# The first head's queries split by token halves, with the first 128 tokens ahead

### Which function is being tuned?

```python
def peer_ffn(h, w_query, sub_keys, u_emb, v_emb):
    ...
        q = (hc @ w_query).reshape(B, T_CHUNK, PEER_HEADS, 2, PEER_DKEY // 2)
        s = jnp.einsum('bthpd,hpnd->bthpn', q, sub_keys).astype(jnp.float32)
        s_top, i_top = lax.top_k(s, PEER_TOPK)
        cand = (s_top[..., 0, :, None] + s_top[..., 1, None, :]).reshape(B, T_CHUNK, PEER_HEADS, PEER_TOPK * PEER_TOPK)
        cand_idx = (i_top[..., 0, :, None] * PEER_NKEYS + i_top[..., 1, None, :]).reshape(cand.shape)
        g_s, pos = lax.top_k(cand, PEER_TOPK)
        e_idx = jnp.take_along_axis(cand_idx, pos, axis=-1)
        g = jax.nn.softmax(g_s, axis=-1)
        u = u_emb[e_idx]
        act = jax.nn.gelu(jnp.einsum('btd,bthkd->bthk', hc, u).astype(jnp.float32), approximate=False)
        return jnp.einsum('bthk,bthkd->btd', (g * act).astype(h.dtype), v_emb[e_idx])
```

### What was edited?

The raw product of the first head's queries is made in two halves: first tokens 0 to 127 with the shift columns (130 columns, `first_pair(0, ...)`), later tokens 128 to 255 into another PSUM bank. VectorE finishes the first tokens' queries first, makes seven of sixteen half-width pieces of `hp`, searches the first eight experts, and only then makes the other nine pieces and the second tokens' queries. TensorE's `query(2)` waits for those. ScalarE takes the first exponential between the copies of query tiles 2 and 3. The gather into buffer 8 waits for query tile 3, that into buffer 9 for tile 5, and the third lot of gathers waits for the second tokens' queries. ScalarE also writes the scaled input with the shift columns between the halves.

```diff
                 ve.tensor_tensor(s8[:, 0, :], s8[:, 0, :], s8[:, kt, :], ALU.add).then_inc(s_sum, 1)
             V.wait_ge(*r_root["ffn"])
             root = rr[:, norms.index("ffn") % 2, :]
-            for kt in range(8):
-                V.wait_ge(*xa_done["ffn", kt])
-                hp_done.then_inc(ve.scalar_tensor_tensor(out=hp[:, kt, :], in0=root, scalar=M[:, 2, 24 + kt:25 + kt],
-                                                         in1=xa["ffn"][:, kt, 0:256], op0=ALU.mult, op1=ALU.add), kt)
-            V.wait_ge(s_rt, 1)
-            ve.reciprocal(rt[:], ps[1][:, 0:4]).then_inc(s_rtd, 1)
-            for n in range(2):
+
+            def first_queries(n):
                 c = slice(128 * n, 128 * n + 128)
                 for d, name in enumerate(raw_names("ffn")):
                     if n == 0:
                         shift_share("ffn", d)
                         V.wait_ge(*shifted["ffn", d])
+                    elif d == 0:
+                        V.wait_ge(*dense[raw_names("ffn")[1]])
                     ins = ve.scalar_tensor_tensor(out=pq[:, d, c], in0=root[:, c], scalar=shifts["ffn"][:, d:d + 1],
-                                                  in1=raw_bank[d][:, c], op0=ALU.mult, op1=ALU.add)
+                                                  in1=(ps[0][:, 128 * d:128 * d + 128] if n else raw_bank[d][:, 0:128]), op0=ALU.mult, op1=ALU.add)
                     if n:
                         out_v.then_inc(ins, name)
                     else:
                         ins.then_inc(s_pq, 1)
+
+            def h_by_root(n, kts):
+                c = slice(128 * n, 128 * n + 128)
+                for kt in kts:
+                    V.wait_ge(*xa_done["ffn", kt])
+                    hp_done.then_inc(ve.scalar_tensor_tensor(out=hp[:, kt, c], in0=root[:, c], scalar=M[:, 2, 24 + kt:25 + kt],
+                                                             in1=xa_first[kt][:, n, :], op0=ALU.mult, op1=ALU.add), (n, kt))
+
+            first_queries(0)
+            V.wait_ge(s_rt, 1)
+            ve.reciprocal(rt[:], ps[1][:, 0:4]).then_inc(s_rtd, 1)
+            h_by_root(0, range(7))
 
 
             def best16(vals, idx, src, work):
...
 
             route = route_steps()
             V.wait_ge(s_const, 5)
-            for i in range(5):
+            next(route)
+            h_by_root(0, range(7, 8))
+            h_by_root(1, range(8))
+            first_queries(1)
+            for i in range(4):
                 next(route)
             for l in range(128):
                 dot(l)
...
             key_scores(0, (0,))
             turned(0)
             turned(1)
+            query(2)
+            chosen(0)
+            query(3)
             key_scores(0, (1,))
-            query(2)
-            query(3)
             key_scores(1)
-            chosen(0)
             query(4)
             query(5)
             turned(2)
...
                         G.wait_ge(s_eu8, 2 if g else 1)
                     else:
                         G.wait_ge(s_eu, 8 * n + h + 1)
+                    if row_of[g] in (8, 9) and row_prev[g] is None:
+                        G.wait_ge(*dense[used[W0 + 2 * row_of[g] - 13]])
                     if row_prev[g] is not None:
                         G.wait_ge(s_mix, row_prev[g] + 1)
                     sm, _ = row_in(g)
...
             G.wait_ge(s_mod, NM)
             gather(0)
             gather(1)
+            G.wait_ge(*out_v[raw_names("ffn")[1]])
             gather(2)
             for l in range(3, 128):
-                if l == 4:
-                    G.wait_ge(*dense[used[W0 + 5]])
                 if l == G1 // 2:
                     G.wait_ge(*dense[used[-1]])
                 gather(l)
...
                         if kt == 7:
                             dense.then_inc(mm, name)
 
+            def first_pair(n, kts):
+                c = slice(130 * n, 130 * n + (128 if n else 130))
+                for kt in kts:
+                    T.wait_ge(*xa_done["ffn", kt])
+                    for d in range(2):
+                        o = ps[0][:, 128 * d:128 * d + 128] if n else raw_bank[d][:, 0:130]
+                        mm = te.matmul(o, unit_src(W0 + d)[:, kt * 128:kt * 128 + 128], xa["ffn"][:, kt, c],
+                                       start=(kt == 0 and not n * d), stop=(kt == 7), skip_group_check=bool(n))
+                        if kt == 7:
+                            dense.then_inc(mm, ("wq", 0, d, 0) if n else ("wq", 0, d, 0, "first tokens"))
+
             def raw_rows(n):
 
                 names, i = raw_names(n), raw_at[n]
                 for d in range(2):
                     T.wait_ge(*unit_in(i + d))
+                if n == "ffn":
+                    first_pair(0, range(6))
+                    mean_of_sum(n)
+                    first_pair(0, range(6, 8))
+                    T.wait_ge(*r_root[n])
+                    for t in range(2):
+                        mm = te.matmul(ps[1][:, 2 * t:2 * t + 2], rr[0:1, norms.index(n) % 2, 128 * t:128 * t + 128],
+                                       ones[0:1, 0:2], start=True, stop=True)
+                    mm.then_inc(s_rt, 1)
+                    first_pair(1, range(2))
+                    return
                 for kt in range(8):
                     T.wait_ge(*xa_done[n, kt])
                     for d in range(2):
...
                                        start=(kt == 0), stop=(kt == 7))
                         if kt == 7:
                             dense.then_inc(mm, names[d])
-                    if kt == (2 if n == "ffn" else 1):
+                    if kt == 1:
                         mean_of_sum(n)
-                    if kt == 5 and n == "ffn":
-                        T.wait_ge(*r_root[n])
-                        for t in range(2):
-                            mm = te.matmul(ps[1][:, 2 * t:2 * t + 2], rr[0:1, norms.index(n) % 2, 128 * t:128 * t + 128],
-                                           ones[0:1, 0:2], start=True, stop=True)
-                        mm.then_inc(s_rt, 1)
 
             def toks_unit(w, b, u, outs, last=True):
                     i = first[w, b] + u
...
             for u in range(4):
                 out2_rows(1, u)
 
-            def key_scores(h):
-                for n in range(2):
+            def key_scores(h, halves=(0, 1)):
+                for n in halves:
                     if h == n == 0:
                         T.wait_ge(s_pq, 2)
                     for k in range(2) if h or n else ():
...
                 T.wait_ge(*unit_in(W0 + k))
                 T.wait_ge(*empty(row_tiles[row_at[name] - 2]))
                 for kt in range(8):
-                    T.wait_ge(*hp_done[kt])
+                    T.wait_ge(*hp_done[1, kt])
                     mm = te.matmul(row_bank(name)[:, 0:256], unit_src(W0 + k)[:, kt * 128:kt * 128 + 128], hp[:, kt, :],
                                    start=(kt == 0), stop=(kt == 7))
                 dense.then_inc(mm, name)
...
                     T.wait_ge(s_hn, t - 1)
                 for k in range(4):
                     c, kt = slice(t // 2 * 128, t // 2 * 128 + 128), 4 * (t % 2) + k
-                    T.wait_ge(*hp_done[kt])
+                    T.wait_ge(*hp_done[t // 2, kt])
                     mm = te.transpose(ps[6 + t % 2][:, k * 128:k * 128 + 128], hp[:, kt, c], ident[:])
                 mm.then_inc(s_hnp, 1)
 
             T.wait_ge(s_sub, 16)
             raw_rows("ffn")
+            key_scores(0, (0,))
+            first_pair(1, range(2, 8))
             turn_h(0)
             turn_h(1)
-            key_scores(0)
+            T.wait_ge(*empty(("wq", 0, 1, 0)))
             T.wait_ge(s_rtd, 1)
             query(2)
             query(3)
+            key_scores(0, (1,))
             key_scores(1)
             query(4)
             query(5)
...
```

More of the change, by code:

```diff
@@ L222, in program @@
               for n, at in (("mlp0", 2048), ("conv", 5104), ("mlp1", 2048), ("b2", 2048), ("ffn", 2048))}
+        xa_first = [HID[:, 2048 + 258 * k:2308 + 258 * k].rearrange("p (n t) -> p n t", n=2)[:, :, 0:128] for k in range(8)]
         a_of = {"mlp0": 1, "conv": 2, "mlp1": 3, "b2": 3, "ffn": 5}
@@ L249, in program @@
                 row_tiles += [("gmix", 0), ("gmix", 1)]
+            if name == "wq" and (b, u) == (0, 0):
+                dense_names += [("wq", 0, d, 0, "first tokens") for d in range(2)]
             dense_names += new
@@ L354, in program @@
         s_sig, s_sum = sem("act_first_gate"), sem("dve_last_squares")
-        hp_done = Steps(sem("dve_h_by_root"), range(8))
+        hp_done = Steps(sem("dve_h_by_root"), [(n, k) for n in range(2) for k in range(8)])
         s_rt, s_rtd, s_pq = sem("pe_root_turned"), sem("dve_rstd_of_tokens"), sem("dve_first_queries")
@@ L576, in shift_columns @@
             def shift_columns(n, b):
-                affined.then_inc(ve.tensor_copy(xa[n][:, :, 256:258], b.unsqueeze(2).broadcast_to([128, 8, 2])), (n, "b"))
```

(13 more changed lines are left out.)

### What does the profiler show before the change?

The page is one execution under the profiler, slowest core; times in us unless marked ns, Lnnn a source line. Parts: engine busy times, 40 slices in busy tenths (PEclk is TensorE's granted clock), DMA queues, the critical chain, the costliest instruction groups (busy, mean ns, idle before and its releaser), DMA issues.

```text
span 1520.7 us, 20247 instructions
## 1 busy us (share of the span) xinstructions
PE 1374.4 (90%) x7310; PEld 1006.7 (66%) x7310; DVE 1188.6 (78%) x2402; ACT 720.7 (47%) x1636; POOL 341.6 (22%) x312
## 2 busy tenths in 40 slices
PE   8999999999999999999999999998787687877776
PEld 3878899999897999999888855444332232322222
DVE  6977888887998689897787787778877777767645
ACT  4555565456476755556354444333433343333322
POOL 1100100001000100003001354444644354434440
PEclk9999999999999999999999999999999899999999
DMA  9764369998530489994433699999999999999995
GB/s 388 316 243 161 144 224 357 361 351 312 208 126 1 167 330 369 349 343 160 167 111 139 238 422 422 420 422 421 420 422 421 422 421 421 422 422 421 422 421 243
DMA packets 66341, 477.12 MB, mean 314 GB/s; under 512 B 7361, under 2 KB 7361, under 8 KB 9153
## 3 DMA queue, kind: packets, MB, share of 16 engines
q0 software_dynamic: 36864, 268.45, 42.5%
q1 hardware_dynamic: 29376, 207.37, 36.5%
q10 hardware_dynamic: 2, 0.01, 0.0%
HBM read 474.75 MB, written 1.05 MB: 313 GB/s over the span
## 4 chain that ended last, share of the span: by engine, by line
PE 52%; DMA 30%; DVE 10%; ACT 4%; issue 2%; POOL 1%; ACTq 0%; DVEq 0%; POOLq 0%
DMA ring<-in_uv,crow 11%; DMA row_x<-in_uv,crow 9%; PE ps L2344 7%; PE ps L1896 5%; PE ps L1897 5%; PE ps L1898 5%; DMA HID<-in_uv,crow 5%; PE ps L2213 3%; DMA ring<-in_um 3%; PE ps L2216 3%; PE ps L2215 3%; PE ps L2240 3%; PE ps L2357 2%; DVE WB L537 2%; PE ps L1929 2%
## 5 line engine op out<-in xcount | busy, mean ns | idle before, releaser
L537 DVE TENSOR_TENSOR WB<-ring,WB 128x1024 fp32r<-128x1024 f32 x208 | 256.0, 1233 | 46.7 <-ACT WB L1366 44.6
L1366 ACT ACTIVATE WB<-ring 128x1024 fp32r<-128x1024 f32 x208 | 218.5, 1052 | 120.4 <-PE ps L2216 87.0
L1896 PE MATMUL ps<-hH,WB 128*128 128x256 f32 x752 | 216.1, 287 | 5.3 <-DVE WB L537 3.3
L2344 PE MATMUL ps<-ring,P 128*128 128x512 f32 x376 | 175.1, 611 | 46.0 <-ACT P L1727 46.0
L1898 PE MATMUL ps<-hH,WB 128*128 128x256 f32 x752 | 213.4, 284 | 0.0
L1897 PE MATMUL ps<-hL,WB 128*128 128x256 f32 x752 | 213.3, 284 | 0.0
L1717 ACT ACTIVATE On<-On 128x2 f32<-128x2 f32 x126 | 25.6, 203 | 358.7 <-DVE On L1282 358.6
L522 DVE CUSTOM_DVE_ANT_0 ring<-ring,crow,cols 128x1024 f32<-128x1024 f32 x128 | 163.7, 1281 | 20.0 <-DMA ring<-in_um 19.8
L2344 PEld LDWEIGHTS ps<-ring,P 128*128 128x128 f32 x376 | 69.7, 193 | 149.3 <-ACT P L1727 77.2
L1282 DVE CUSTOM_DVE_ANT_0 ring<-ring,cT 128x1024 f32<-128x1024 f32 x94 | 114.5, 1225 | 62.9 <-DMA ring<-in_uv,crow 62.2
L1896 PEld LDWEIGHTS ps<-hH,WB 128*128 128x128 f32 x752 | 144.7, 192 | 7.9 <-DVE WB L537 4.3
(11 more groups left out here) (353 smaller groups left out, 2899.1 us busy)
## 6 DMA issues: line engine op xcount, KB each, us to landing
ring<-in_stream SPq DMA_DIRECT2D x112, 1024.0 KB, 6.1
ring<-in_um SPq DMA_DIRECT2D x66, 1024.0 KB, 7.5
ring<-in_wm SPq DMA_DIRECT2D x4, 1024.0 KB, 12.8
bias<-in_bias SPq DMA_DIRECT2D x2, 2048.0 KB, 15.4
HID<-in_um SPq DMA_DIRECT2D x4, 512.0 KB, 18.3
row_h<-in_stream SPq DMA_DIRECT2D x2, 1024.0 KB, 8.0
ring<-in_uv,crow POOLq DMA_INDIRECT x94, 27.5
xT<-in_xT SPq DMA_DIRECT2D x1, 1024.0 KB, 8.9
```

What stands on the lines that cost most here:

```text
L537: ve.tensor_tensor(unit_dst(j, 1), unit_src(j), f(unit_dst(j, 0)), ALU.subtract).then_inc(s_lo, 1)
L1366: se.activation(unit_dst(j, 0), unit_src(j), ACT.Copy).then_inc(s_hi, 1)
L1896: te.matmul(o, wh[:, c], hi[:, kt, :], start=(kt == 0), stop=False)
L2344: mm = te.matmul(ps[4 + 2 * n + q][:, :], diag[:, g % 8, :], row_ap[row_of[g]][:, 1024 + q * 512:1536 + q * 512], start=(g % 128 == 0), st ...
```

### How fast was the old version?

| what | value |
|---|---|
| median of three executions | 1522.34 us (1521.53 to 1522.73) |
| profiled execution, its span | 1522.05 us, 1520.7 us |
| TensorE / VectorE / ScalarE / GpSimd busy | 90 / 78 / 47 / 22% |
| gathers moved by the software queue | 268.45 MB |
| first gather's issue starts, second one's | 861.12 us, 863.05 us |
| first eight experts' indices all written | 862.78 us |
| first head's search for sixteen done, weights of its gates | 872.11 us |
| gathers into buffers 8 and 9 issued | 874.15 us, 875.50 us |

### What happened to the run time?

The edit hardly moved the run time (+0.17%).

The kernel with the change takes 1524.32 us (median; 1521.96 to 1528.24), against 1522.08 us before in the same comparison: ratio 1.0017, 95% interval 1.0010 to 1.0023. So it is slower, by about 2.6 us as the ratio has it, within the predicted range and within 0.2% at the median. The profiled execution took 1525.14 us, its span 1523.8 us.

The account below looks back on a forecast made before the run. The last stage was taken as bound by gathers filling the DMA engines; -2.1 us (earlier start) + 2.5 (dry stream) + 0.5 (ramp) gave about +0.9 us, so 1523.2 us, with 1520.3 to 1526.0 us held 8 times in 10.

Parts of the forecast that it names:

- A full stream sets the end: Last stage: gathers fill the DMA engines at 421 GB/s from about 863 us, so the end follows the stream's start.
- The first gather moves up by 2.1 us: Start of the gather stream: narrower query matmuls let the search begin near 856.4 instead of 858.50 us, gathers about 2.1 us sooner.
- Query tile 2 starts near 863.8 us, and the first mix 21.5 us behind it: TensorE: tile 2 waits for VectorE, starting near 863.8 instead of 858.25 us; first mix moves from 879.77 to about 885.4 us.
- 2 to 3 us dry and a ramp of 0.5 us: Gather stream: ten gathers run out before the first refill's data flows, costing 2 to 3 us; the ramp adds 0.5 us.
- The way to the other side: If query tile 2 came some 3 us sooner than reckoned: no dry stretch, the whole 2.1 us kept, 1520.2 us.
- The ninth gather and the exponential: Ninth gather and ScalarE's first exponential, both earlier: they only keep the queue full until the first refill; no separate gain given.

### Why the forecast came out right, and where its terms were off

"After 9.5 us" and the like are counted here from the start of the raw products, the first head's query products with which the stage begins; times such as 888 us are counted from the start of the span.

**The main cause.** The gathers fill the DMA engines at 421 GB/s almost to the end, so the end moves with the start of that stream, and with every hole in it. The change starts it sooner and then lets it run dry: query tiles 2 and 3 on TensorE wait for VectorE's work that now stands behind the search, so the first mix, with which TensorE frees the first of ten buffers, comes 5.9 us later (after 37.5 against 31.6 us). Of this 4.0 us are the later start of query tile 2, and 1.9 us lie behind it, where TensorE ran the two tiles in part at half clock. From 888 to 892 us the stream moved 104 GB/s instead of 422, a loss of 3.0 us, and 0.8 us more in the ramp behind it. With nothing of the change but a first mix that nine more stand-in matmuls (products that nothing uses) make late, the kernel before showed the same hole and took 1525.03 us against 1521.39. With VectorE's old order of work put back in the change, it took 1521.45 us against the same 1521.39: the loss was gone.

**A full stream sets the end: right.** The forecast had the last stage bound by the gathers. The rate from 920 to 1480 us is 421 GB/s before and after, and the hole was never recovered, neither in the change nor with the late mix alone.

**The first gather moves up by 2.1 us: mis-sized.** It came 3.4 us sooner (after 9.5 against 12.9 us). The search began after 6.9 us where the forecast's times put it at 8.2: twelve matmuls of 130 columns took 2.84 us, 0.24 us each and not the estimated 0.27, so the products ended after 4.2 us instead of 4.8, and the search followed 2.7 us behind them instead of 3.4. But not all of it reached the stream. From 7 to 30 us behind the start of the raw products the DMA engines moved 318 GB/s where they had moved 281, which puts the stream only 2.0 us ahead (37 x 23 / 421), by luck close to the forecast's 2.1. The last half unit of query weights (0.52 MB, 1.25 us at 421 GB/s) is fetched once the first query tiles are done; it was issued at 856.55 us before and had landed ahead of the gathers, while in the change it was issued at 858.67 us, landed 3.6 us later, and shared the engines with the first gathers, issued from 859.20 us on. The ten gathers had run out 29.3 us behind the first issue (859.20 to about 888.5 us), but after 28.1 us in the kernel before with the late mix (860.77 to about 888.9), where the fetch came ahead. That difference, 1.2 us, is about the fetch's own time. With VectorE's old order in the change the fetch was ahead of the gathers again, and there the first gather's 0.6 us arrived whole: the stream stood 0.7 us ahead, counted in the same way. No run took the fetch away alone, so its part is argued and not shown.

The Trainium skill, in "DMA: Bandwidth & Descriptors", section "SWDGE vs HWDGE vs iDMA", says that a DMA engine takes turns between the queues that feed it. The 1.2 us agree with that.

**Query tile 2 starts near 863.8 us, and the first mix 21.5 us behind it: the sum right by luck, both terms off.** Tile 2 started after 14.1 us where the forecast's times put it at 15.6, sooner like the search ahead of it. From there to the mix it took 23.4 us, as tiles 2 and 3 took 8.86 us instead of 7.07; so the mix came after 37.5 us where 37.2 was forecast. The granted clock was 0.50 from 865 to 867 us, which is the lower level, 1.2 GHz, after TensorE had waited 1.81 and 2.28 us with one transpose between. That the clock might fall had not entered the forecast, which took TensorE's time to the mix from the kernel before. With four stand-in matmuls in these waits the clock stayed at 1.0, the two tiles took 7.17 us, and the kernel took 1521.72 us, the time before (ratio 1.0002): by the medians nearly all of the change's 1.0017 hung on these waits, though the two intervals (1.0010 to 1.0023, and 0.9993 to 1.0011) just touch.

The Trainium skill, in "TensorE: Matmul & The Clock Gate", section "HAM oscillation — how this bites in real kernels", says that an idle gap between bursts drops the clock and lets the next burst start slow. The traces agree: 0.50 behind the waits here, and 0.50 again when, with the waits filled and the stand-ins ahead of the first mix left out, that mix followed 3.28 us of idleness.

**2 to 3 us dry and a ramp of 0.5 us: right in kind, a little small.** 3.0 and 0.8 us were measured. The sum with the measured terms is -3.4 + 1.2 + 3.0 + 0.8 = +1.6 us, and the end of the span, counted from the raw products, moved from 672.5 to 674.1 us, by 1.6. The forecast of +0.9 us came that near in part by luck: too small a gain of the first gather stood against the unforeseen cost of the fetch and too small a loss.

The measured ratio stands for +2.6 us (1.5 to 3.5), nearly three times the forecast's +0.9; the 1.6 us lie at the low end of that interval, and whether the change costs more than these terms stays open. The other 1.5 us of the profiles' difference of 3.1 us are no part of this sum: they are there long before the stage, as a weight transfer issued at 668.24 us before is issued at 669.74 us in the profile after. The raw products began between 847.8 and 851.2 us in the six profiled executions, and none of the six kernels differs in the matmuls ahead of them.

**The way to the other side: not open as it was put.** The forecast named a query tile 2 that starts 3 us sooner as the way to keep the whole gain. With VectorE's old order in the change, tile 2 started 4.2 us sooner (after 9.9 us), but the search and the first gather went back with it (12.4 us), and the kernel took the time before: with these orders VectorE does either the search or the work for tile 2 first.

**The ninth gather and the exponential: as forecast, without weight.** The gather into buffer 8 was issued at 873.41 us, when the engines were full (426 GB/s in each of the stretches from 870 to 882 us) and stayed so to 888 us. It wasn't tried alone. In the change ScalarE's exponential ahead of the copy of query tile 3 held nothing up; with VectorE's old order put back it held TensorE up for 2.77 us.

### What carries over to other kernels?

Where a stream through a ring of buffers sets the end, an earlier first fill is worth only what the first refill can follow: ahead of such a change, count the time from the first fill's issue to the first refill's, and compare it with how long the fills that are out last. Here ten fills of 2.49 us each lasted, with their slow start, about 28 us, and about 29 us with the other fetch between them; the refill came after 20.8 us before and after 30.1 us in the change. Work moved behind an urgent step has waiters of its own: look at which engine's fixed order stands behind it, and at the clock of the engine that then waits.

### What was not expected of the hardware?

Two waits of 1.81 and 2.28 us, with one transpose between, were followed by a clock of 0.50 and made two query tiles 1.8 us longer; 3.28 us of idleness ahead of a mix did the same (5.37 us for eight half matmuls that take 3.60), and so did a single wait of 2.77 us (8.74 us for two query tiles). A gather that meets an empty queue moved its first bytes only about 1.8 us behind the start of its issue: issued at 889.31 us, first bytes near 891.1 us; in the other five profiled executions such a gather took 1.5 to 1.9 us. And for some 10 us behind the hole the stream ran below its full rate, 385 GB/s from 892 to 902 us where it had run at 419, though the DMA engines were 98% busy.
